# Mixture of experts: five of six steps of four experts become eight mixed steps of three

### What is the reference?

```python
def moe(x, w_router, router_bias, w_gate, w_up, w_down, ws_gate, ws_up, ws_down):
    scores = jax.nn.sigmoid((xt @ w_router).astype(jnp.float32))
    _, idx = lax.top_k(scores + router_bias.astype(jnp.float32), TOP_K)
    ...
    def expert_block(args):
        xb, e = args
        hb = jax.nn.silu(xb @ w_gate[e]) * (xb @ w_up[e])
        return hb @ w_down[e]
    ...
    routed = jnp.zeros((T, D), jnp.float32).at[tok_sorted].add(g_sorted[:, None] * yb[dest].astype(jnp.float32))
    shared = (jax.nn.silu(xt @ ws_gate) * (xt @ ws_up)) @ ws_down
    return (routed + shared.astype(jnp.float32)).astype(x.dtype).reshape(shp)
```

### What was edited?

Five of the six steps of four and two of the nineteen steps of two per layer become eight steps of three (M): one expert of up to 64 rows and two of up to 32. The one with 64 rows is multiplied in two column groups of 32 with the same weights, so a step of three has four matmuls per piece of the contraction, as a step of four has. The order has 28 letters instead of 27. The two sizes come from different places in the ranking, so the columns of the permutation are filled by four instructions in place of one, and the one-hot columns of a mixed step by two. Experts held to 32 rows: 20 instead of 24.

```diff
-STATIC, DOUBLE, QUAD = 2, 2, 24
-CAP = {"T": 64, "D": 128, "Q": 32}
+SEQUENCE = "TMMTTTTTMTTTTMTTTTMDMMTTMTDQ"
+WIDTHS = {"T": [64, 64], "D": [128], "M": [64, 32, 32], "Q": [32] * 4}
+STATIC, DOUBLE = 2, SEQUENCE.count("D")
+MIXED, QUADS = SEQUENCE.count("M"), SEQUENCE.count("Q")
+SMALL = 2 * MIXED + 4 * QUADS
+M0 = NE - 3 * MIXED - 4 * QUADS
 def plan():
...
-    for i, kind in enumerate("TQTTTTTTQTDQTDQTTTTTTQTTTTQ"):
...
+def rank_of(c):
+
+    i, k = (c - M0) // 3, (c - M0) % 3
+    return c if not M0 <= c < M0 + 3 * MIXED else M0 + i if k == 0 else M0 + MIXED + 2 * i + k - 1
+
+
+def parts(kind):
+
+    if kind == "M":
+        return [(slice(32 * i, 32 * i + 32), (0, 0, 1, 2)[i]) for i in range(4)]
+    w = WIDTHS[kind][0]
+    return [(slice(w * q, w * q + w), q) for q in range(P // w)]
...
-                    ids = [r if r < STATIC else sp.value_load(eint[0:1, r:r + 1], min_val=0, max_val=NE - 1) for r in range(r0, r0 + m)]
+                    ids = [r if r < STATIC else sp.value_load(eint[0:1, r:r + 1], min_val=0, max_val=NE - 1) for r in map(rank_of, range(c0, c0 + m))]
...
                     for c in range(KC):
-                        for q, r in enumerate(parts(m)):
+                        for r, q in parts(kind):
                             mm = pe.matmul(gub[r, :], hg[:, b, c, r], gu_slot[(n0 + q) % U][:, :, c, :], start=(c == 0), stop=(c == KC - 1))
...
-                            for q, r in enumerate(parts(m)):
+                            for r, q in parts(kind):
                                 mm = pe.matmul(yb[half][r, :], hsT[:, f, r], d_slot[(n0 + q) % U][:, f, half * 512:(half + 1) * 512],
...
-                dve.tensor_scalar(perm, ranked[0:NE, :], GUB[l][0:NE, 256:257], None, ALU.is_equal).then_inc(perm_ready, 1)
+                mine = GUB[l][0:NE, 256:257]
+                mixed = perm[:, M0:M0 + 3 * MIXED].rearrange("p (i k) -> p i k", k=3)
+                dve.tensor_scalar(perm[:, 0:M0], ranked[0:NE, 0:M0], mine, None, ALU.is_equal)
+                dve.tensor_scalar(mixed[:, :, 0:1], ranked[0:NE, M0:M0 + MIXED].unsqueeze(2), mine, None, ALU.is_equal)
+                dve.tensor_scalar(mixed[:, :, 1:3], ranked[0:NE, M0 + MIXED:M0 + 3 * MIXED].rearrange("p (i k) -> p i k", k=2), mine, None, ALU.is_equal)
+                dve.tensor_scalar(perm[:, M0 + 3 * MIXED:], ranked[0:NE, M0 + 3 * MIXED:], mine, None, ALU.is_equal).then_inc(perm_ready, 1)
...
+                    runs = [(0, 1), (1, 3)] if kind == "M" else [(0, m)]
+                    lo = 0
+                    for a, b in runs:
+                        w = WIDTHS[kind][a]
+                        full = [P, G, b - a, w]
+                        ins = dve.tensor_tensor(onehot[:, p % 2, :, lo:lo + (b - a) * w].rearrange("p g (q s) -> p g q s", q=b - a),
+                                                cs("slot", 0, w).unsqueeze(1).unsqueeze(1).to_broadcast(full),
+                                                srt[:, :, 0, c0 + a:c0 + b].unsqueeze(3).to_broadcast(full), ALU.is_equal)
+                        lo += (b - a) * w
+                    ins.then_inc(oh_ready, 1)
```

More of the change, by code:

```diff
@@ L39 @@
 U = 4
-STATIC, DOUBLE, QUAD = 2, 2, 24
-CAP = {"T": 64, "D": 128, "Q": 32}
+SEQUENCE = "TMMTTTTTMTTTTMTTTTMDMMTTMTDQ"
[4 more added lines that the diff above has]
+M0 = NE - 3 * MIXED - 4 * QUADS
 def plan():
-    rank = {"T": [0], "D": [STATIC], "Q": [NE - QUAD]}
-    n_of = {"T": 2, "D": 1, "Q": 4}
+    column = {"T": STATIC + DOUBLE, "D": STATIC, "M": M0, "Q": NE - 4 * QUADS}
     steps, n = [], 1
-    for i, kind in enumerate("TQTTTTTTQTDQTDQTTTTTTQTTTTQ"):
[L50 to L53, removed]
-    return steps
+    for i, kind in enumerate(SEQUENCE):
+        m = len(WIDTHS[kind])
+        steps += [(kind, column[kind] if i else 0, m, n)]
+        column[kind] += m if i else 0
+        n += m
+    return steps
+def rank_of(c):
[6 more added lines that the diff above has]
+    return [(slice(w * q, w * q + w), q) for q in range(P // w)]
 STEPS = plan()
@@ L114, in constants @@
     out["spread"] = np.repeat((t % ROWS)[:, None] == np.arange(G)[None, :], P, axis=1)
-    caps = np.array([1024 + 64, 512 + 64] + [128] * DOUBLE + [64] * (NE - QUAD - STATIC - DOUBLE) + [32] * QUAD)
+    caps = np.array([1024 + 64, 512 + 64] + [128] * DOUBLE + [64] * (NE - SMALL - STATIC - DOUBLE) + [32] * SMALL)
     out["caps"] = np.broadcast_to(caps, (P, NE))
@@ L468, in _ @@
                 load_down(0, A["ws_down"][l], d_in[l][0])
-                for s, (kind, r0, m, n0) in enumerate(STEPS):
+                for s, (kind, c0, m, n0) in enumerate(STEPS):
                     if s == 1:
                         sp.wait_ge(id_ready, l + 1)
-                    ids = [r if r < STATIC else sp.value_load(eint[0:1, r:r + 1], min_val=0, max_val=NE - 1) for r in range(r0, r0 + m)]
+                    ids = [r if r < STATIC else sp.value_load(eint[0:1, r:r + 1], min_val=0, max_val=NE - 1) for r in map(rank_of, range(c0, c0 + m))]
                     for q in range(m):
@@ L989, in gather @@
                     mm.then_inc((hga_filled, hgb_filled)[half], 1)
-                def parts(m):
-                    return [slice(P // m * q, P // m * (q + 1)) for q in range(m)]
                 def gate_up(p, b):
-                    kind, r0, m, n0 = STEPS[p]
+                    kind, c0, m, n0 = STEPS[p]
                     after(pe, hga_ev, base + p + 1)
@@ L1013, in turn @@
                         mm = pe.matmul(tb[:, 256:256 + 4 * m], onehot[:, b, g, :],
-                                       rkg[:, g, r0:r0 + m, :].rearrange("p a n -> p (a n)"), start=(g == 0), stop=(g == 1))
+                                       rkg[:, g, c0:c0 + m, :].rearrange("p a n -> p (a n)"), start=(g == 0), stop=(g == 1))
                     mm.then_inc(t_done, 1)
                 def down(p):
-                    kind, r0, m, n0 = STEPS[p]
+                    kind, c0, m, n0 = STEPS[p]
                     after(pe, hsT_ready, base + p + 1)
@@ L1695, in turned @@
                     dve.tensor_copy(sl[:, 0:1], tb[:, 256:257])
-                    m = STEPS[p][2]
-                    for q in range(m):
-                        r = slice(P // m * q, P // m * (q + 1))
+                    lo = 0
+                    for q, w in enumerate(WIDTHS[STEPS[p][0]]):
+                        r = slice(lo, lo + w)
                         a = 256 + 4 * q
                         ins = dve.tensor_scalar(sl[r, 1:2], tb[r, a + 1:a + 2], tb[r, a + 2:a + 3], tb[r, a + 3:a + 4], ALU.add, ALU.add)
+                        lo += w
                     ins.then_inc(sl_ready, 1)
@@ L1763, in then @@
                         dve.wait_ge(ov["step"], n)
-                    then(dve.tensor_scalar(cap, key, ranked[:, NE - QUAD - 1:NE - QUAD], 32.0, ALU.is_ge, ALU.mult))
+                    then(dve.tensor_scalar(cap, key, ranked[:, NE - SMALL - 1:NE - SMALL], 32.0, ALU.is_ge, ALU.mult))
                     for last, op in ((STATIC + DOUBLE - 1, ALU.add), (STATIC - 1, ALU.subtract)):
```

### What does the profiler show before the change?

One profiled execution on the slowest core, in us unless ns is written; L12 is line 12 of the kernel. 1 busy time (PEld: TensorE's weight loads), 2 busy tenths in 40 slices (PEclk: granted clock), 3 DMA queues, 4 the chain that ended last, 5 costly groups with the idle time before them and its releaser, 6 DMA issues.

```text
span 1602.1 us, 21268 instructions
## 1 busy us (share of the span) xinstructions
PE 1410.5 (88%) x8529; PEld 693.6 (43%) x8529; DVE 582.0 (36%) x1276; ACT 325.6 (20%) x606; POOL 86.3 (5%) x145
## 2 busy tenths in 40 slices
PE   4899998789988989889799987888998889998984
PEld 1345556434434434334244455464444434444431
DVE  1125435323323233323446145253333333333333
ACT  1101323112212111212220324121121112211122
POOL 3400000000000000000032033000000000000000
PEclk8899989989999999989989998899999999999997
DMA  9986955699999999999976500086999999999992
GB/s 336 360 313 209 382 185 219 274 388 419 382 406 403 408 405 419 374 392 418 357 239 228 171 0 14 1 350 264 420 419 374 400 407 370 418 419 377 420 419 99
DMA packets 106082, 514.98 MB, mean 321 GB/s; under 512 B 9545, under 2 KB 10740, under 8 KB 55936
## 3 DMA queue, kind: packets, MB, share of 16 engines
q1 hardware_dynamic: 99952, 498.55, 78.0%
q0 software_dynamic: 6032, 15.06, 2.9%
HBM read 508.21 MB, written 2.24 MB: 319 GB/s over the span
## 4 chain that ended last, share of the span: by engine, by line
PE 73%; DMA 17%; DVE 4%; SPq 2%; issue 1%; ACT 1%; DVEq 0%; ACTq 0%
PE bank L1002 26%; DMA big<-in_w_up_dram 13%; PE bank L642 10%; PE bank L1025 8%; PE bank L987 6%; PE bank L1034 6%; DMA big<-in_w_ada_dram 4%; PE bank L632 4%; PE bank L652 2%; PE bank L838 2%; PE bank L943 2%; SPq L454 1%; PE bank L856 1%; PE bank L952 1%; PE bank L614 1%
## 5 line engine op out<-in xcount | busy, mean ns | idle before, releaser
L1002 PE MATMUL bank<-big 128*64 128x512 f32 (+2 forms) x2048 | 417.1, 648 | 85.5 <-DMA big<-in_w_up_dram 83.7
L1002 PEld LDWEIGHTS bank<-big 128*64 128x64 f32 (+2 forms) x2048 | 137.2, 138 | 359.1 <-issue 359.1
L1025 PE MATMUL bank<-big 128*64 128x512 f32 (+2 forms) x1024 | 197.1, 597 | 1.0 <-DVE big L1694 1.0
L642 PE MATMUL bank<-big,hT 128*128 128x512 f32 (+1 forms) x416 | 178.6, 590 | 6.8 <-DVE hT L1380 5.1
L987 PEld LDWEIGHTS bank<-onehot,big 128*128 128x128 bf16 x2592 | 145.8, 98 | 42.6 <-issue 42.6
L987 PE MATMUL bank<-onehot,big 128*128 128x128 bf16 x2592 | 162.4, 219 | 0.0
L1686 DVE TENSOR_TENSOR big<-big,bank 128x256 f32<-128x256 f32 x54 | 22.7, 421 | 365.5 <-ACT big L1261 365.5
L1034 PE MATMUL bank<-big,back 128*128 128x512 bf16 x648 | 148.7, 379 | 6.0 <-DVE big L1714 6.0
L1267 ACT ACTIVATE big<-bank,sl 128x512 bf16<-128x512 f32 x108 | 74.2, 687 | 347.0 <-PE bank L1025 347.0
L1709 DVE SCALAR_TENSOR_TENSOR xn<-bank,sl,big 128x512 f32<-128x512 f32 x108 | 81.0, 750 | 127.5 <-ACT big L1267 127.5
L642 PEld LDWEIGHTS bank<-big,hT 128*128 128x128 f32 x416 | 80.5, 195 | 104.7 <-issue 94.0
(11 more groups left out here) (290 smaller groups left out, 1058.2 us busy)
## 6 DMA issues: line engine op xcount, KB each, us to landing
big<-in_w_gate_dram SPq DMA_DIRECT2D x128, 1024.0 KB, 11.1
big<-in_w_up_dram SPq DMA_DIRECT2D x128, 1024.0 KB, 13.5
big<-in_w_down_dram SPq DMA_DIRECT2D x128, 1024.0 KB, 13.9
big<-in_w_ada_dram SPq DMA_DIRECT2D x24, 2048.0 KB, 12.7
big<-in_w_in_rec_dram SPq DMA_DIRECT2D x8, 2048.0 KB, 11.4
big<-in_w_in_attn_dram SPq DMA_DIRECT2D x4, 2048.0 KB, 20.5
big<-in_w_out_attn_dram SPq DMA_DIRECT2D x2, 2048.0 KB, 13.9
big<-in_w_out_rec_dram SPq DMA_DIRECT2D x2, 2048.0 KB, 10.6
```

Of the source, the lines that this page charges most:

```text
L642: mm = pe.matmul(bk[:, 0:w.shape[2]], hT[:, c, g * P:(g + 1) * P], w[:, c, :], start=(c == 0), stop=(c == KC - 1))
L1002: mm = pe.matmul(gub[r, :], hg[:, b, c, r], gu_slot[(n0 + q) % U][:, :, c, :], start=(c == 0), stop=(c == KC - 1))
L1025: mm = pe.matmul(yb[half][r, :], hsT[:, f, r], d_slot[(n0 + q) % U][:, f, half * 512:(half + 1) * 512], start=(f == 0), stop=(f == 1))
```

### How long did it take before?

| | |
|---|---|
| median of 3 runs (lowest, highest) | 1605.37 us (1602.6, 1605.92) |
| profiled execution: time, span | 1603.83 us, 1602.1 us |
| mean granted TensorE clock | 0.936 |
| busy: PE, PEld, DVE, ACT, POOL | 88%, 43%, 36%, 20%, 5% |
| HBM read | 508.21 MB |
| expert stage of layer 1 (1100 to 1520 us) | 401 GB/s moved |
| chain that ended last | PE 73%, DMA 17%, DVE 4% |

### Did it help?

The edit saved 1.3% of the run time.

| | before | changed |
|---|---|---|
| median (lowest to highest) | 1605.09 us (1602.6 to 1605.92) | 1583.62 us (1578.87 to 1585.89) |
| profiled span | 1602.1 us | 1582.6 us |
| mean granted clock | 0.936 | 0.954 |
| PE busy | 1410.5 us (88%) | 1422.7 us (90%) |

The changed kernel is faster by 21.5 us: ratio 0.9865, 95% interval 0.9839 to 0.9891. The same 508.21 MB are read.

The account below looks back on a forecast made before the run. Weight transfers bound the expert stage, 480 us per layer against 451 on TensorE; of some 42 us of queue pauses a third stays, about 28 us gained less a microsecond or two of VectorE preparation: 1578 us, range 1564 to 1597.

Parts of the forecast that it names:

- the added steps are covered: Expert stage: TensorE takes 16.1 us per step whatever its experts; 28 steps are 451 us per layer, under 480 of transfers.
- the share of the rests that would go: Expert stages: a third of the queue's some 42 us of pauses in both layers stays, about 28 us gained.
- the rests sit at the steps of four: Expert stage: the queue's pauses lie around steps of four, which need all four slots; down to 139 GB/s for 5 us.
- The way it could have been slower (TensorE not covered, 1610 us): Expert stages: 32 us of added steps, minus 43 of waits, plus 16 of stretched products, some 1610 us; slower 0.08.

### Why was the prediction right, and where its sizes were off?

- **What was forecast.** 1578 us, range 1564 to 1597, faster; measured 1583.62, in the range. The forecast gain was 27 us, the measured one 21.5.
- **The main cause, shown.** The expert stage (from a layer's first gate-and-up product to its last combine) is bound by the transfer of its weights, and the change makes the queue of these transfers rest less. The 191 MB that each layer loads in one stretch would take some 456 us at the full 419 GB/s; they took 478 and 477 us before and 468 and 469 after, a rate of 400 to 401 GB/s against 408 to 409. The stages took 497.3 and 494.8 us before and 485.3 and 485.9 after. With half of every expert's bytes left out, the changed kernel was slower than the one before, 1519.76 against 1496.49 us: once transfers no longer bound, the two added steps must be paid. With a third of the combine products left out of the changed kernel, 48 us of TensorE's work, the time did not fall (1585.67 us).
- **Why the rests become fewer.** A step of four needs all four weight slots, so nothing of the next step can be loaded until its gate-and-up product is done; a step of three leaves one slot. That the free slot is needed is shown by an added wait: when the loads behind each mixed step were held until its product was done, the time rose by 48 us to 1631.91, and the queue fell to 388 GB/s. Sizes and order act together. With only half of the replacement (four mixed steps per layer, three steps of four left) it was 1617.49 us in one order and 1581.79 in another; all eight mixed steps side by side gave 1625.18. The old sizes in one other order stayed at 1604.61. So of four kernels with mixed steps two gained and two lost, and one of the two that gained still had half of the steps of four. One reordering without smaller steps did not help; that no order of the old sizes could is not shown.
- **Right: the added steps are covered.** The prediction took 16.1 us of TensorE for a step without waits, whatever its number of experts. It is 16.09 us for a step of one or two experts and 16.22 for a mixed one (577.12 to 593.34 in a kernel with four mixed steps per layer), and the gate-and-up product of a mixed step took 7.07 to 7.08 us, as that of a step of four. Added up on TensorE's side, the outcome is 32.2 us for two steps, minus 31.6 us of waits (85.5 to 53.9), minus 23.1 us of stretched products (417.1 to 408.1, though two more belong 14.1 us more): -22.5, against 20.8 us measured in the stages.
- **Too large: the share of the rests that would go.** The prediction put the queue's rests at 21 us per layer, 42 in both, let a third of them stay and so took 28 us as the gain. The 42 measures about 42. What stayed is about 23 us and not 14; some 19 us of rests went, less than half. This share, chosen without a row for it, is the mis-sized term. The other 2 to 3 us of the 20.8 us that the stages became shorter lie at their ends. The rests that stayed lie in part behind adjacent mixed steps: behind the pair at 315 and 337 us the changed kernel's queue moved 357 GB/s from 350 to 360 us, and behind the pair at 639 and 660 us 353 GB/s from 670 to 680 us.
- **Too simple: the rests sit at the steps of four.** The prediction placed the rests around the steps of four, ahead of which the queue runs empty. In part the trace agrees: the 5 us windows with 170, 139 and 165 GB/s at 430, 665 and 1335 us each stand ahead of one, and after the change no 5 us of the stretches are below 290 GB/s. But in a kernel with half of the replacement, the slow one of its two orders, the queue rested about 10 us around a step of one that stood ahead of a mixed step. A rest needs full slots, and those come from any stretch in which TensorE is the slower one.
- **The way it could have been slower (TensorE not covered, 1610 us).** That sum paid 32 us for the added steps, took back half of the 85.5 us of waits and let eight more products be stretched. The waits did fall by less than half, 31.6 us, but the products got shorter in sum and not longer, because the waits are now mostly 0.2 to 1.7 us. The profile of the kernel before shows the clock behind a long one:

```profile
443.95 8.77 PE L1002 MATMUL bank<-big 128*32 128x512 f32 x64 [3.42 <-DMA big<-in_w_up_dram]
...
444.00:448.00 4.00, 4.00 (x28) 1.43 (x32) 0.00 (x0) 0.00 (x0) 0.00 (x0) 0.65 1.03 424
```

A granted 0.65 is a mix of the two levels, 1.2 and 2.4 GHz, against 1.00 in the windows without a wait. The Trainium skill, "TensorE: Matmul & The Clock Gate", section "Part 1: The HAM clock gate", says that the gate passes fewer clock pulses when TensorE has been idle; by that rule long waits cost twice, and the trace agrees: the product after this one took 8.77 us instead of 7.07.

### What carries over to other kernels?

When two engines are nearly level, price a schedule by the bytes over the full rate plus the rests of the queue, and look for windows in which the queue is below its full rate: those, not TensorE's busy share, are what a new schedule can win. Where the order leaves a choice, keep a buffer free through the step that holds its buffers longest, and spend the lead that a cheap step builds up directly behind it; a step count that is higher costs nothing while the transfers cover it. Try the order together with the sizes, since here the order of the same steps moved the time by 36 to 42 us, more than the change itself.

### What did the runs show of the hardware that I had not expected?

- One core alone moved 419 GB/s from HBM for tens of microseconds (600 to 640 us), 418 to 419 in the long runs of other orders too. The Trainium skill, "DMA: Bandwidth & Descriptors", section "Bandwidth", measures 425 GB/s for a 16 MB load by a core whose neighbour at the same HBM is idle, and gives each of the two about 358 GB/s when both load. The trace, of a core that ran alone, agrees with the first figure (419, and 410 to 411 over 380 us); no run here has two cores at work.
- Taking work from TensorE made its products longer: with a third of the combine removed, the gate-and-up product went from 408.1 to 424.9 us at the same number of matmuls. It had 14 waits of over 3 us in front of it instead of six, and the granted clock over 340 to 720 us was 0.96 instead of 0.99. In the kernel before with half the weights' bytes, a product behind a wait of 2.29 us took 7.07 us and one behind 3.08 us took 8.77; but in the changed kernel with its free slot held back one behind 3.40 us took only 7.09, so the length of the wait does not settle it alone:

```profile
318.49 7.07 PE L1009 MATMUL bank<-big 128*32 128x512 f32 x64 [2.29 <-DMA big<-in_w_up_dram]
...
1050.39 8.77 PE L1009 MATMUL bank<-big 128*32 128x512 f32 x64 [3.08 <-DMA big<-in_w_up_dram]
...
1263.41 7.09 PE L1018 MATMUL bank<-big 128*64 128x512 f32 x32 [3.40 <-DMA big<-in_w_up_dram]
```
